# State-space stage of a hybrid encoder step: running sums and spread roots from a split operand

## The chip, the cores and the metric

The kernel is one inference step of a one-layer hybrid encoder and runs on one core of a Trainium2 chip. The metric is the device time of one execution in microseconds (us); lower is better. The core has TensorE (PE in the profile; its weight loads are shown apart as PEld), VectorE (DVE), ScalarE (ACT), GpSimd (POOL) and SyncE (SP, here only a queue of transfers). Everything is float32. The type `F32R` names float32 data that was rounded for a faster product on TensorE. A product of two full float32 tiles is one call in the kernel and shows in the trace as two weight loads and two MATMUL records; a product of `F32R` tiles shows as one load and one record.

## The reference, cut to what matters

The state-space branch works on 32 heads in 8 groups of 4, over 1,024 prompt positions and 8 samples of 16. The part that the change touches is the running sum of the decay rates in each chunk and the normalisation over each group's 256 columns.

```python
def ssd_scan(xh, a, bm, cm, h0):
    ...
    def step(h, inp):
        xc, ac, bc, cc = inp
        ...
        acum = jnp.cumsum(ac.astype(jnp.float32), axis=1)
        seg = acum[:, :, None] - acum[:, None, :]
        decay = jnp.exp(jnp.where(causal, seg, -jnp.inf))
        cb = jnp.einsum("blgn,bsgn->blsg", cc, bc)
        y = jnp.einsum("blsgr,bsgrp->blgrp", cb[..., None] * decay, xc)
        y = y + jnp.einsum("blgn,bgrpn->blgrp", cc, h) * jnp.exp(acum)[..., None]
        ...
def ssd_branch(...):
    ...
    y = y * jax.nn.silu(z.astype(jnp.float32)).reshape(y.shape)
    y = y.reshape(b, T, SSM_GROUPS, GROUP_NORM_DIM)
    y = y * lax.rsqrt(jnp.mean(y * y, axis=-1, keepdims=True) + EPS)
    ...
```

## The kernel before

The kernel runs in phases, one after the other. Projections come first, then `ssd_groups` (from 915 to 1,452 us of the trace), then attention, the merge of the branches, and the long expert part. Only `ssd_groups` is changed.

**Tiling.** All 1,152 positions are cut into nine chunks of 128 (`NT` is 9; the last chunk holds the samples). `over_groups` visits the eight groups in order; groups 2 to 7 are a hardware loop over pairs. Within a group, every engine's program walks over steps c = 0 to 8, written out by hand, and semaphores alone tie the engines together. There is no scheduler.

**TensorE in one step** does, in this order:

- `prepare` for the next chunk: two transposes of x (L760), one of b (L761), the product of b and c (L762), and then the running sums `psA` (L767): for each of the four heads of the group, a [128, 128] stationary operand that is one column of `vg` (the decay rates) repeated 128 times, against the triangular matrix `tri` as the moving operand;
- in steps 0 to 3 a part of the sample states of the group before (`states`, L821), in step 4 its `variances` (L830, nine products with one moving column each);
- in steps 0, 1, 3, 5, 6 and 7 a block of 24 products for the branch gates (`gates`, L779), which are already rounded split products of 384 columns;
- in steps 5 and 6 `spread` of the group before (L842): the reciprocal roots `rs`, one column for each chunk, are repeated as the stationary operand against the identity, so that every partition gets all roots in `psR`; eight products in step 5 and one in step 6;
- `scan` of the present chunk (L801 to L808).

So each group has 36 products at L767 and, for the group before, 9 at L842. In steps 2, 4 and 8 there is no gate block. Step 8 goes from L767 straight into `scan`, step 4 from L767 to L830.

**VectorE** copies a group's decay vectors into `vg` in step 4 of the group before (`decays_of`, L1026), adds the mask to the running sums (`before_scan`, L1041), takes the reciprocal of the roots in step 5 (`reciprocals`, L1000) and multiplies by the spread roots in steps 6 and 7 (`normalize`, L1010). At the end of the phase the last group's variances, roots and spread follow with nothing beside them.

**ScalarE** takes the two exponentials of the running sums (L880, L883) and the root (L911).

Of the kernel before, what the change touches and what calls it, by code (L numbers as in the profile page):

```python
# [11 lines left out]
P = 128  # L12
# [5 lines left out]
NT = T // P  # L18
# [20 lines left out]
G, R = 8, 4  # L39
# [13 lines left out]
F32 = mybir.dt.float32  # L53
F32R = mybir.dt.float32r
U32 = mybir.dt.uint32
ALU = mybir.AluOpType
ACT = mybir.ActivationFunctionType
AX = mybir.AxisListType
ds = bass.ds
START = 1  # L60
# [33 lines left out]
def open_(nc, ctx):  # L94


    held = []

    def clear():
        if held:  # L100
            nc.clear_and_free_semaphores(held)
            nc.all_engine_barrier()
    ctx.callback(clear)

    def sb(name, shape, dt=F32):
        return ctx.enter_context(nc.sbuf_tensor(name, shape, dt))

    def pb(name, shape):
        return ctx.enter_context(nc.psum_tensor(name, shape, F32))

    def sem(name, n=None, at=START):
        got = [nc.alloc_semaphore(name if n is None else f"{name}{i}") for i in range(n or 1)]
        held.extend(got)
        for s in got:
            if at:

                starter = (nc.gpsimd, nc.vector, nc.scalar, nc.sync)[s.num % 4]
                starter.sem_inc(s, at)
        return got[0] if n is None else got
    return sb, pb, sem  # L120
# [503 lines left out]
def ssd_groups(nc, io, per, scr, vec, h):  # L624
# [8 lines left out]
    with ExitStack() as ctx:  # L633
        sb, pb, sem = open_(nc, ctx)
        xT, bT, cT, zT = sb("sd_xT", [P, 2, 2, T]), sb("sd_bT", [P, 2, T]), sb("sd_cT", [P, 2, T]), sb("sd_zT", [P, 2, T])
        h0 = sb("sd_h0", [P, NB, W])
        hp = sb("sd_h", [P, W])
        vg = sb("sd_vec", [P, 2, 4, NT, R])
        skip, gain = sb("sd_skip", [P, G, 2]), sb("sd_gain", [P, G, 2])
        sg = sb("sd_skip_gain", [P, 2, 2, 2])  # L640

        y, rs = sb("sd_y", [P, 2, 2, T]), sb("sd_rs", [P, NT])
# [10 lines left out]
        psA = pb("sd_psA", [P, 512])  # L653
        psY = pb("sd_psY", [P, 2, 512])
        psR = pb("sd_psR", [P, 2, 512])
# [7 lines left out]
        vg_ready = sem("sd_vg", 2)  # L663
# [4 lines left out]
        sq_r, sum_r, var_r, root_r, rec_r, spread_r, used_r = (sem("sd_" + n) for n in ("sqr", "sumr", "varr", "rootr", "recr", "spreadr", "usedr"))  # L668
        y_out, y_st, hs_st, hp_st = sem("sd_yout", 2), sem("sd_yst", 2), sem("sd_hsst"), sem("sd_hpst")
        yg_r = sem("sd_yg")  # L670
        chain = sem("sd_chain")
        block = begin(nc, ctx)
        ident, ones = per["const"][:, C_ID:C_ID + P], per["const"][:, C_ONE:C_ONE + P]
        tri = [per["const"][:, C_TRI + n * P:C_TRI + (n + 1) * P] for n in range(2)]
# [72 lines left out]
        def _(pe):  # L747
            mm = nc.tensor.matmul

            def prepare(i, s, c):  # L750

                q, u, ms, at = chunk(i, s, c)
                if c == 0:
                    pe.wait_ge(x_in[s], i * 64 + 64 + START)
                    pe.wait_ge(vg_ready[s], i + 1 + START)
                pe.wait_ge(xdt_r[q], u + START)
                pe.wait_ge(bk_r[q], u + START)
                pe.wait_ge(mt_r[q], u + START)
                for j in range(2):
                    nc.tensor.transpose(psT[:, q, j * P:(j + 1) * P], xT[:, s, j, at], ident)  # L760
                nc.tensor.transpose(psT[:, q, 2 * P:3 * P], bT[:, s, at], ident)  # L761
                mm(psT[:, q, 3 * P:4 * P], bT[:, s, at], cT[:, s, at], start=True, stop=True).then_inc(tr[q], 1)  # L762
                pq, n = previous(i, s, c)
                pe.wait_ge(seg_r[pq], n + START)
                pe.wait_ge(ea_r[pq], n + START)
                for r in range(R):
                    last = mm(psA[:, r * P:(r + 1) * P], vg[:, s, 0, c, r:r + 1].to_broadcast([P, P]), tri[ms], start=True, stop=True)  # L767
                last.then_inc(cum[q], 1)

            def gates(i, s, n):  # L770
# [62 lines left out]
            def spread(i, s, first, end):  # L833

                g = i * 2 + s
                pe.wait_ge(rec_r, g + 1 + START)
                for n in range(first, end):
                    a, w = COLS[n]
                    if n >= 2:
                        pe.wait_ge(used_r, g * NV + n - 1 + START)  # L840
                    for t in range(w // P):
                        last = mm(psR[:, n % 2, t * P:(t + 1) * P], rs[:, a // P + t:a // P + t + 1].to_broadcast([P, P]), ident, start=True, stop=True)  # L842
                    last.then_inc(spread_r, 1)

            def group(i, s, before, nxt):
                for c in range(NT):
# [10 lines left out]
                        spread(*before, *SPREAD[c])  # L857
                    scan(i, s, c)

            prepare(0, 0, 0)  # L860
            over_groups(pe, group)
            for p in range(PAIRS):
# [130 lines left out]
        def _(dve):  # L993
            v = nc.vector
            PER = 2 * (2 + (LAST - 1))

            def reciprocals(i, s):
                g = i * 2 + s
                dve.wait_ge(root_r, g + 1 + START)
                v.reciprocal(rs[:], rs[:]).then_inc(rec_r, 1)  # L1000

            def normalize(i, s, n):
                g = i * 2 + s
# [19 lines left out]
                v.tensor_tensor(sq[:, 0], sq[:, 0], sq[:, 1], ALU.add).then_inc(sum_r, 1)  # L1023

            def decays_of(i, s):
                v.tensor_copy(vg[:, s].rearrange("p k t r -> p (k t r)"), vec[:, ds(i * 2 + s, 1)].rearrange("p g k t r -> p (g k t r)")).then_inc(vg_ready[s], 1)  # L1026

            def scalars_of(ch, i, s):
                g = i * 2 + s
# [84 lines left out]
            def group(i, s, before, nxt):  # L1114
                ch = Steps(dve, chain, PER, i, before=2 + s * PER // 2)
                for c in range(NT):
# [24 lines left out]
                    if c == LAST:  # L1141
                        gated(i, s)

            dve.wait_ge(small, 32 + START)
            decays_of(0, 0)
            scalars_of(Steps(dve, chain), 0, 0)
# [1579 lines left out]
```

## Time and profile before

| | |
|---|---|
| Time, median of 3 runs | 4880.63 us (4875.52 to 4882.52) |
| Profiled execution, its own time | 4877.16 us |
| Span of its trace | 4875.0 us |
| PE busy | 4501.8 us, 92% |
| DVE busy | 3520.9 us, 72% |
| ACT busy | 1814.5 us, 37% |
| POOL busy | 1519.1 us, 31% |
| Mean granted TensorE clock | 0.961 |

The span runs from the first to the last instruction; the profiled execution's own time is 2.2 us longer, and the median of the runs is 3.5 us above that. Busy shares are of the whole kernel, and the stages differ, so the state-space stage has to be read from windows of its own. MATMUL records overlap each other, because the time of a record holds its passage through the array. What one record costs the engine is the distance from its start to the next one's start, not its duration.

### The profile page before, as it was taken

Reading aid. Unit: us, or ns where it says so; the run is one execution under the profiler, and the core shown is the slowest. Engines: PE = TensorE matmul, PEld = TensorE weight load, DVE = VectorE, ACT = ScalarE, POOL = GpSimd, SP = SyncE. Lnnn points to the kernel's source line nnn. Section 1 sums busy time; section 2 is a strip of 40 time slices with the busy share of each in tenths; the row PEclk is TensorE's granted clock in tenths of the full one; section 3 lists DMA queues with packets and bytes.
Section 4 is the critical chain, followed back from the end, with each engine's and each line's share of the span. In section 5 each row is a group of like instructions: output and inputs, shape, how many; then the busy total and the mean of one; then the engine's idle time right before and its main releaser. Section 6 shows DMA issues by size and latency. Waiting matters only on the chain. (4 is left out here: it accounts for less than half of the span.)

```text
span 4875.0 us, 82654 instructions
## 1 busy us (share of the span) xinstructions
PE 4501.8 (92%) x28695; PEld 4177.5 (86%) x28695; DVE 3520.9 (72%) x6718; ACT 1814.5 (37%) x3800; POOL 1519.1 (31%) x1358
## 2 busy tenths in 40 slices
PE   7999999799989899969885779999999999999996
PEld 5999999799976598968874669999999999999995
DVE  3101555476754323447999979999999999999998
ACT  3111333244435531234444963333333333333332
POOL 0000000011210000000000017777777777777773
PEclk8999999899988899989997999999999999999998
DMA  4332222344433244338995569999999999999996
GB/s 164 107 137 96 87 89 84 129 141 142 138 115 62 68 161 168 140 124 306 352 329 199 207 235 367 359 378 372 371 370 375 375 370 362 372 380 377 377 371 247
DMA packets 351143, 1170.28 MB, mean 240 GB/s; under 512 B 40160, under 2 KB 91808, under 8 KB 344608
## 3 DMA queue, kind: packets, MB, share of 16 engines
q0 software_dynamic: 147456, 536.94, 29.3%
q1 hardware_dynamic: 160544, 483.06, 27.7%
q10 hardware_dynamic: 43008, 148.53, 8.1%
q8 instruction: 78, 1.28, 0.1%
q14 instruction: 57, 0.47, 0.0%
HBM read 971.20 MB, written 197.46 MB: 240 GB/s over the span
## 5 line engine op out<-in xcount | busy, mean ns | idle before, releaser
L2280 POOL DMA_INDIRECT ex_vr<-in_expert_v,ex_at x512 | 637.8, 1246 | 231.8 <-issue 154.3
L2278 POOL DMA_INDIRECT ex_ur<-scr_u_rows,ex_at x512 | 569.5, 1112 | 277.2 <-issue 118.1
L2467 DVE SCALAR_TENSOR_TENSOR ex_acc_rows<-ex_vr,ex_wt,ex_acc_rows 128x1024 f32<-128x1024 f32 x512 | 648.9, 1277 | 1.0 <-DMA ex_vr<-in_expert_v,ex_at 0.3
L2459 DVE SCALAR_TENSOR_TENSOR ex_ur<-ex_ur,h_rows 128x1024 f32<-128x1024 f32 x512 | 616.0, 1217 | 32.0 <-DMA ex_ur<-scr_u_rows,ex_at 30.8
L2272 POOL COPY ex_at<-picked_at 128x4 uint32 x128 | 96.5, 754 | 1465.5 <-POOLq L125 1465.0
L990 POOL TENSOR_TENSOR sd_cts<-sd_cT,sd_ea 128x512 f32<-128x512 f32 x72 | 98.6, 1369 | 1261.2 <-ACT sd_ea L880 1261.2
L2290 PE MATMUL ex_ps<-hd_hi,ex_u_hi 128*128 128x320 f32 x2048 | 469.5, 310 | 19.9 <-PEq L125 16.4
L2290 PE MATMUL ex_ps<-hd_lo,ex_u_hi 128*128 128x320 f32 x2048 | 469.3, 311 | 0.0
L2290 PE MATMUL ex_ps<-hd_hi,ex_u_lo 128*128 128x320 f32 x2048 | 468.5, 310 | 0.0
L2381 ACT ACTIVATE ex_gel<-ex_dot 128x1 f32<-128x1 f32 x512 | 103.7, 203 | 897.4 <-DVE ex_ur L2459 897.3
L479 DVE TENSOR_TENSOR pr_w_lo<-pr_w,pr_w_hi 128x1024 fp32r<-128x1024 f32 x56 | 68.6, 1226 | 487.8 <-ACT pr_w_hi L475 487.8
L2290 PEld LDWEIGHTS ex_ps<-hd_hi,ex_u_hi 128*128 128x128 f32 x2048 | 343.6, 189 | 20.6 <-issue 17.7
L2310 PE MATMUL ex_pv<-ex_g_hi,ex_v_hi 128*128 128x320 f32 x1024 | 329.1, 321 | 21.3 <-DVE ex_acc L2453 20.7
L2290 PEld LDWEIGHTS ex_ps<-hd_lo,ex_u_hi 128*128 128x128 f32 x2048 | 344.8, 189 | 0.0
L2290 PEld LDWEIGHTS ex_ps<-hd_hi,ex_u_lo 128*128 128x128 f32 x2048 | 344.1, 189 | 0.0
L331 PE MATMUL pr_ps<-h_hi,pr_w_hi 128*128 128x384 f32 x1392 | 320.7, 338 | 13.1 <-DVE h_lo L304 9.9
L331 PE MATMUL pr_ps<-h_lo,pr_w_hi 128*128 128x384 f32 x1392 | 317.8, 336 | 0.0
L331 PE MATMUL pr_ps<-h_hi,pr_w_lo 128*128 128x384 f32 x1392 | 317.6, 335 | 0.0
L2310 PE MATMUL ex_pv<-ex_g_lo,ex_v_hi 128*128 128x320 f32 x1024 | 316.8, 309 | 0.0
L2310 PE MATMUL ex_pv<-ex_g_hi,ex_v_lo 128*128 128x320 f32 x1024 | 315.3, 308 | 0.0
L331 PEld LDWEIGHTS pr_ps<-h_hi,pr_w_hi 128*128 128x128 f32 x1392 | 248.1, 189 | 18.7 <-issue 15.0
L331 PEld LDWEIGHTS pr_ps<-h_lo,pr_w_hi 128*128 128x128 f32 x1392 | 249.7, 189 | 0.0
(363 smaller groups left out, 11130.1 us busy)
## 6 DMA issues: line engine op xcount, KB each, us to landing
pk_raw_u<-in_expert_u SPq DMA_DIRECT2D x128, 512.0 KB, 6.5
scr_u_rows<-pk_rows_u ACTq DMA_DIRECT2D x128, 512.0 KB, 6.2
ex_u<-in_expert_u SPq DMA_DIRECT2D x128, 512.0 KB, 6.7
ex_v<-in_expert_v SPq DMA_DIRECT2D x128, 512.0 KB, 8.2
scr_gate<-gt_stage SPq DMA_DIRECT2D x10, 4096.0 KB, 12.6
ex_gate<-scr_gate SPq DMA_DIRECT2D x32, 1280.0 KB, 8.8
pr_w<-in_w_main SPq DMA_DIRECT2D x58, 512.0 KB, 4.6
scr_xbc<-pr_out ACTq DMA_DIRECT2D x32, 576.0 KB, 3.8
```

Of the source, the lines that this page charges most:

```text
L331: last = nc.tensor.matmul(ps[:, c, 0:CW], w[a][:, k], x[b][:, k, c * CW:(c + 1) * CW], start=(k == 0 and (a, b) == SPLIT[0]), stop=(k == k ...
L479: nc.vector.tensor_tensor(w2[1][:, s], w[:, s], w2[0][:, s].bitcast(F32), ALU.subtract).then_inc(w_lo[s], 1)
L990: nc.gpsimd.tensor_tensor(cts[:, q], cT[:, s, at].unsqueeze(1).to_broadcast([P, R, P]), ea[:, q], ALU.mult).then_inc(cts_r[q], 1)
L2272: nc.gpsimd.tensor_copy(at_now[:, h], at[:, :, ds(b * 2 + h, 1)].rearrange("p s j -> p (s j)")).then_inc(now_r, 1)
L2278: nc.gpsimd.indirect_dma_start(out=ur[:, s], out_offset=None, in_=scr["u_rows"], in_offset=by).then_inc(ur_in[s], 16)
L2280: nc.gpsimd.indirect_dma_start(out=vr[:, s], out_offset=None, in_=io["expert_v"].rearrange("j i d -> (j i) d"), in_offset=by).then_inc(vr_ ...
L2290: last = nc.tensor.matmul(ps[:, c, 0:HW], u2[x][:, e, k], hd[y][:, k, c * HW:(c + 1) * HW], start=(k == 0 and (x, y) == SPLIT[0]), stop=(k ...
L2310: last = nc.tensor.matmul(pv[:, 0:HW], v2[x][:, e, d * P:(d + 1) * P], g2[y][:, r, e, c * HW:(c + 1) * HW], start=(e == 0 and (x, y) == SP ...
L2381: nc.scalar.activation(gel[:, m:m + 1], dot[:, m:m + 1], ACT.Gelu_apprx_tanh).then_inc(gel_r, 1)
L2459: v.scalar_tensor_tensor(out=ur[:, s], in0=ur[:, s], scalar=1.0, in1=rows[:, s], op0=ALU.mult, op1=ALU.mult, accum_out=dot[:, m:m + 1]).th ...
L2467: v.scalar_tensor_tensor(out=acc_g[:, s], in0=vr[:, s], scalar=wt[:, m:m + 1], in1=acc_g[:, s], op0=ALU.mult, op1=ALU.add).then_inc(row_r[ ...
```

## The change

The running sums and the spread roots are made by `F32R` products. The operand that is not exact is split: a rounded part (`rate[0]`, `root[0]`) and the rest (`rate[1]`, `root[1]`), which VectorE makes with a cast and a subtraction. The triangular matrix and the identity hold only zeros and ones, and are cast once at the start of the stage (`tri_r`, `ident_r`). Each call at L767 and L842 becomes two, accumulating in the same place. On VectorE `decays_of` and `reciprocals` get two more instructions each, each of which waits for the one before it by a semaphore; PE's wait for `vg_ready` and for `rec_r` now ends with the last of them. PE waits once for the three casts of the start.

```diff
--- before.py
+++ after.py
@@ -636,6 +636,10 @@
         hp = sb("sd_h", [P, W])
         vg = sb("sd_vec", [P, 2, 4, NT, R])
+
+        rate = [sb("sd_rate_" + n, [P, 2, NT, R], F32R) for n in ("hi", "lo")]
+        tri_r, ident_r = sb("sd_tri_r", [P, 2, P], F32R), sb("sd_ident_r", [P, P], F32R)
+        root = [sb("sd_root_" + n, [P, NT], F32R) for n in ("hi", "lo")]
         skip, gain = sb("sd_skip", [P, G, 2]), sb("sd_gain", [P, G, 2])
         sg = sb("sd_skip_gain", [P, 2, 2, 2])
 
@@ -668,7 +672,7 @@
         sq_r, sum_r, var_r, root_r, rec_r, spread_r, used_r = (sem("sd_" + n) for n in ("sqr", "sumr", "varr", "rootr", "recr", "spreadr", "usedr"))
         y_out, y_st, hs_st, hp_st = sem("sd_yout", 2), sem("sd_yst", 2), sem("sd_hsst"), sem("sd_hpst")
         yg_r = sem("sd_yg")
-        chain = sem("sd_chain")
+        chain, exact_r, copy_r, rate_hi, root_hi = (sem("sd_" + n) for n in ("chain", "exactr", "copyr", "ratehi", "roothi"))
         block = begin(nc, ctx)
         ident, ones = per["const"][:, C_ID:C_ID + P], per["const"][:, C_ONE:C_ONE + P]
         tri = [per["const"][:, C_TRI + n * P:C_TRI + (n + 1) * P] for n in range(2)]
@@ -764,7 +768,8 @@
                 pe.wait_ge(seg_r[pq], n + START)
                 pe.wait_ge(ea_r[pq], n + START)
                 for r in range(R):
-                    last = mm(psA[:, r * P:(r + 1) * P], vg[:, s, 0, c, r:r + 1].to_broadcast([P, P]), tri[ms], start=True, stop=True)
+                    for n, part in enumerate(rate):
+                        last = mm(psA[:, r * P:(r + 1) * P], part[:, s, c, r:r + 1].to_broadcast([P, P]), tri_r[:, ms], start=(n == 0), stop=(n == 1))
                 last.then_inc(cum[q], 1)
 
             def gates(i, s, n):
@@ -839,7 +844,8 @@
                     if n >= 2:
                         pe.wait_ge(used_r, g * NV + n - 1 + START)
                     for t in range(w // P):
-                        last = mm(psR[:, n % 2, t * P:(t + 1) * P], rs[:, a // P + t:a // P + t + 1].to_broadcast([P, P]), ident, start=True, stop=True)
+                        for half, part in enumerate(root):
+                            last = mm(psR[:, n % 2, t * P:(t + 1) * P], part[:, a // P + t:a // P + t + 1].to_broadcast([P, P]), ident_r[:], start=(half == 0), stop=(half == 1))
                     last.then_inc(spread_r, 1)
 
             def group(i, s, before, nxt):
@@ -857,6 +863,7 @@
                         spread(*before, *SPREAD[c])
                     scan(i, s, c)
 
+            pe.wait_ge(exact_r, 3 + START)
             prepare(0, 0, 0)
             over_groups(pe, group)
             for p in range(PAIRS):
@@ -997,7 +1004,11 @@
             def reciprocals(i, s):
                 g = i * 2 + s
                 dve.wait_ge(root_r, g + 1 + START)
-                v.reciprocal(rs[:], rs[:]).then_inc(rec_r, 1)
+                v.reciprocal(rs[:], rs[:]).then_inc(root_hi, 1)
+                dve.wait_ge(root_hi, g * 2 + 1 + START)
+                v.tensor_copy(root[0][:], rs[:]).then_inc(root_hi, 1)
+                dve.wait_ge(root_hi, g * 2 + 2 + START)
+                v.tensor_tensor(root[1][:], rs[:], root[0][:].bitcast(F32), ALU.subtract).then_inc(rec_r, 1)
 
             def normalize(i, s, n):
                 g = i * 2 + s
@@ -1023,7 +1034,12 @@
                 v.tensor_tensor(sq[:, 0], sq[:, 0], sq[:, 1], ALU.add).then_inc(sum_r, 1)
 
             def decays_of(i, s):
-                v.tensor_copy(vg[:, s].rearrange("p k t r -> p (k t r)"), vec[:, ds(i * 2 + s, 1)].rearrange("p g k t r -> p (g k t r)")).then_inc(vg_ready[s], 1)
+                g = i * 2 + s
+                v.tensor_copy(vg[:, s].rearrange("p k t r -> p (k t r)"), vec[:, ds(g, 1)].rearrange("p g k t r -> p (g k t r)")).then_inc(copy_r, 1)
+                dve.wait_ge(copy_r, g + 1 + START)
+                v.tensor_copy(rate[0][:, s], vg[:, s, 0]).then_inc(rate_hi, 1)
+                dve.wait_ge(rate_hi, g + 1 + START)
+                v.tensor_tensor(rate[1][:, s], vg[:, s, 0], rate[0][:, s].bitcast(F32), ALU.subtract).then_inc(vg_ready[s], 1)
 
             def scalars_of(ch, i, s):
                 g = i * 2 + s
@@ -1141,6 +1157,9 @@
                     if c == LAST:
                         gated(i, s)
 
+            for n in range(2):
+                v.tensor_copy(tri_r[:, n], tri[n]).then_inc(exact_r, 1)
+            v.tensor_copy(ident_r[:], ident).then_inc(exact_r, 1)
             dve.wait_ge(small, 32 + START)
             decays_of(0, 0)
             scalars_of(Steps(dve, chain), 0, 0)
```

PE's program in step 4 of the first group that has a group before it, from the transposes of `prepare` to the first one-column product. Before, `const` is the table that holds `tri`, and `x3` stands for three more calls of the same kind:

```order
L761 MATMUL sd_psT<-const,sd_bT 128x128
L762 MATMUL sd_psT<-sd_cT,sd_bT 128x128
L767 MATMUL sd_psA<-const,sd_vec 128x128 [waits fr_hi,fr_normed]
L767 MATMUL sd_psA<-const,sd_vec 128x128 x3
L830 MATMUL sd_psR<-const,sd_zT 128x1 [waits sd_stater,sd_sumr]
```

The same place of the changed program:

```order
L765 MATMUL sd_psT<-const,sd_bT 128x128
L766 MATMUL sd_psT<-sd_cT,sd_bT 128x128
L772 MATMUL sd_psA<-sd_tri_r,sd_rate_hi 128x128 [waits fr_hi,fr_normed]
L772 MATMUL sd_psA<-sd_tri_r,sd_rate_lo 128x128
L772 MATMUL sd_psA<-sd_tri_r,sd_rate_hi 128x128
L772 MATMUL sd_psA<-sd_tri_r,sd_rate_lo 128x128
L772 MATMUL sd_psA<-sd_tri_r,sd_rate_hi 128x128
L772 MATMUL sd_psA<-sd_tri_r,sd_rate_lo 128x128
L772 MATMUL sd_psA<-sd_tri_r,sd_rate_hi 128x128
L772 MATMUL sd_psA<-sd_tri_r,sd_rate_lo 128x128
L835 MATMUL sd_psR<-const,sd_zT 128x1 [waits sd_stater,sd_sumr]
```

Four calls have become eight, with the same waits around them; nothing else has moved on this engine.

VectorE's program in steps 4 and 5 of the same group, before:

```order
L1026 COPY sd_vec<-decay_vec 128x144
L1058 TENSOR_TENSOR sd_seg<-sd_seg,sd_psT 128x512 [waits pr_conv1,fr_spread,fr_lo]
L1000 RECIPROCAL sd_rs<-sd_rs 128x9 [waits sd_rootr]
L1058 TENSOR_TENSOR sd_seg<-sd_seg,sd_psT 128x512 [waits pr_silu0,fr_turned,fr_chain]
```

and in the changed program, where L1074 is what L1058 was:

```order
L1038 COPY sd_vec<-decay_vec 128x144
L1040 CAST sd_rate_hi<-sd_vec 128x36 [waits sd_copyr]
L1042 TENSOR_TENSOR sd_rate_lo<-sd_vec,sd_rate_hi 128x36 [waits sd_ratehi]
L1074 TENSOR_TENSOR sd_seg<-sd_seg,sd_psT 128x512 [waits pr_conv1,fr_spread,fr_lo]
L1007 RECIPROCAL sd_rs<-sd_rs 128x9 [waits sd_rootr]
L1009 CAST sd_root_hi<-sd_rs 128x9 [waits sd_roothi]
L1011 TENSOR_TENSOR sd_root_lo<-sd_rs,sd_root_hi 128x9 [waits sd_roothi]
L1074 TENSOR_TENSOR sd_seg<-sd_seg,sd_psT 128x512 [waits pr_silu0,fr_turned,fr_chain]
```

The four new instructions stand ahead of the masked product of the same step.

## Rows read from the trace of the kernel before

**Rows 1.** The page, part 1: busy time of each engine over the whole span.

```profile
PE 4501.8 (92%) x28695; PEld 4177.5 (86%) x28695; DVE 3520.9 (72%) x6718; ACT 1814.5 (37%) x3800; POOL 1519.1 (31%) x1358
```

**Rows 2.** Windows: us, busy PE, PEld, DVE, ACT, POOL (instructions), PEclk, DMA share, GB/s.

```profile
965.00:1031.00 66.00, 65.95 (x544) 61.15 (x543) 45.08 (x95) 29.10 (x75) 11.60 (x9) 1.00 0.36 126
...
1163.00:1229.00 66.00, 63.38 (x500) 58.63 (x501) 43.90 (x88) 29.20 (x74) 12.42 (x9) 0.95 0.41 138
```

**Rows 3.** Groups by line and shape, 915 to 1,470 us.

```profile
L767 PE MATMUL sd_psA<-const,sd_vec 128*128 128x128 f32 x576 | 79.3, 282 | 3.2 <-ACT sd_ea L880 3.2
...
L842 PE MATMUL sd_psR<-const,sd_rs 128*128 128x128 f32 x144 | 20.7, 295 | 0.6 <-DVE sd_rs L1000 0.6
...
L1090 DVE COPY sd_ea_own<-sd_ea 128x32 f32<-128x32 f32 x8 | 1.4, 180 | 0.0
```

**Rows 4.** Timeline of weight loads, step 8 of a group (start us, us).

```profile
1043.18 0.97 PEld L767 LDWEIGHTS sd_psA<-const,sd_vec 128*128 128x128 f32 x8
1044.27 0.83 PEld L801 LDWEIGHTS sd_psY<-sd_cts,sd_h 128*64 128x64 f32 x13
```

**Rows 5.** Timeline of weight loads, step 4: one-column products, then the scan.

```profile
1015.41 1.75 PEld L830 LDWEIGHTS sd_psR<-const,sd_zT 128*128 128x128 f32 x15
1017.18 0.20 PEld L803 LDWEIGHTS sd_psY<-sd_cts,sd_h 128*64 128x64 f32 x4
```

**Rows 6.** Timeline of MATMUL records in the expert part, F32R operands.

```profile
3005.86 0.22 PE L2301 MATMUL ex_kept_late<-ex_g_hi,ex_v_hi 128*128 128x128 f32 x1
3005.91 0.45 PE L2302 MATMUL ex_kept<-ex_g_hi,ex_v_hi 128*128 128x512 f32 x1
3006.20 0.22 PE L2301 MATMUL ex_kept_late<-ex_g_lo,ex_v_hi 128*128 128x128 f32 x1
```

**Rows 7.** Timeline of the weight loads at the same place.

```profile
3005.86 0.19 PEld L2302 LDWEIGHTS ex_kept<-ex_g_hi,ex_v_hi 128*128 128x128 f32 x1
3005.97 0.19 PEld L2301 LDWEIGHTS ex_kept_late<-ex_g_lo,ex_v_hi 128*128 128x128 f32 x1
```

**Rows 8.** Line L2301: duration ns min/median/max of its records.

```profile
L2301 PE MATMUL ex_kept_late<-ex_g_hi,ex_v_hi x512: 221/223/447, 2916.6 to 4819.1; 128*128 128x128 f32 x171
```

**Rows 9.** Timeline of VectorE, steps 4 and 5 of a group.

```profile
1016.65 0.22 DVE L1026 COPY sd_vec<-decay_vec 128x144 f32<-128x144 f32 x1
1018.80 0.69 DVE L1058 TENSOR_TENSOR sd_seg<-sd_seg,sd_psT 128x512 f32<-128x512 f32 x1 [1.93 <-ACT sd_seg L883]
1019.41 0.42 DVE L1084 TENSOR_TENSOR sd_h<-sd_h,sd_ea 128x256 f32<-128x256 f32 x1
1019.86 0.42 DVE L1085 TENSOR_TENSOR sd_h<-sd_h,sd_psY 128x256 f32<-128x256 f32 x1
...
1021.98 0.20 DVE L1000 RECIPROCAL sd_rs<-sd_rs 128x9 f32<-128x9 f32 x1
1025.55 0.69 DVE L1058 TENSOR_TENSOR sd_seg<-sd_seg,sd_psT 128x512 f32<-128x512 f32 x1 [3.36 <-ACT sd_seg L883]
```

**Rows 10.** Timeline: the spread of the same step on TensorE.

```profile
1024.24 1.93 PEld L842 LDWEIGHTS sd_psR<-const,sd_rs 128*128 128x128 f32 x16
```

**Rows 11.** Timeline: the first products of the stage.

```profile
920.91 0.23 DVE L1026 COPY sd_vec<-decay_vec 128x144 f32<-128x144 f32 x1 [15.78 <-DMA sd_gain<-in_ssm_g]
...
921.25 0.66 PE L760 MATMUL sd_psT<-const,sd_xT 128*128 128x128 f32 x2 [24.18 <-DVE sd_vec L1026]
```

**Rows 12.** Timeline of weight loads in the stage's tail.

```profile
1440.33 3.91 PEld L830 LDWEIGHTS sd_psR<-const,sd_zT 128*128 128x128 f32 x18 [1.63 <-issue]
1444.93 4.08 PEld L842 LDWEIGHTS sd_psR<-const,sd_rs 128*128 128x128 f32 x18 [0.70 <-DVE sd_rs L1000]
```

**Rows 13.** Windows: first L808 to first L779 in two step 5s, and a low stretch.

```profile
1018.26:1020.16 1.90, 1.90 (x18) 1.80 (x16) 1.32 (x3) 1.87 (x4) 0.70 (x1) 1.00 0.87 236
1211.16:1214.44 3.28, 3.28 (x17) 3.07 (x16) 1.96 (x5) 2.08 (x4) 0.71 (x1) 0.56 0.91 223
...
1211.60:1215.00 3.40, 3.40 (x17) 3.22 (x16) 2.14 (x6) 1.64 (x3) 0.27 (x1) 0.50 0.91 270
```

## The prediction

> **What bounds the kernel now.** I read the page first. TensorE is the busiest engine of the whole span, 92% against 72% for VectorE [rows 1], but that is a mean over stages. So the next view is the windows of the changed stage, cut at the length of one group. Of 66 us TensorE is busy for 65.95, VectorE for 45.08 and ScalarE for 29.10 [rows 2]: whatever TensorE's program takes is the time of the stage, and the other engines have 21 us of room and more. A busy record is not the cost of a record, though, since records overlap. The question of this change is the distance between starts, and for that the timelines are read. In the same stretch the second group shown has a clock of 0.95 instead of 1.00, and that will matter below [rows 2].
>
> **The products on TensorE.** L767 has 576 records and L842 144 [rows 3]: 288 and 72 calls of two records each. The changed program has twice the calls, and a call of `F32R` operands is one load and one record, so 720 records stay 720. What is one worth before and after?
>
> Before: eight loads of L767 in a row take 0.97 us, of which the last one's own 0.19 us is taken off and the rest divided by seven, 0.111 us from start to start [rows 4]. What sets the 0.111? The products at L830 have the same 128x128 stationary tile, but one moving column. Fifteen loads take 1.75 us, so (1.75 - 0.19) / 14 = 0.111 us as well [rows 5]. With 128 times fewer columns to stream the distance is the same. It is the weight load that sets the distance, and the streaming lies under it.
>
> After: a rounded record of 128 columns lasts 223 ns [rows 8] where the 32-bit one lasts 282 in the mean, 275 for most [rows 3]. Its stream is some 0.053 us shorter, half of what the same columns take now: in the expert part a record with 512 columns starts 0.05 to 0.06 us behind such a short one [rows 6]. If streaming set the distance, 720 records would give back 720 x 0.056 = 40 us. But the load has to come first. In that same place a rounded load starts 0.11 us behind the load before it [rows 7], its own record is 0.19 us as everywhere, and the pair of records takes 0.34 us from 3005.86 to 3006.20 [rows 6]. A 512-column stream is four times 0.053, 0.21 us, so of the 0.34 some 0.13 is left for the short record, and that is a load of 0.11 and little more, not a stream of 0.055. A rounded load costs what a 32-bit load costs. I take 0.111 us for each of the 720 records: 0 us gained.
>
> The Trainium skill, page "TensorE: Matmul & The Clock Gate", section "Weight-path perf modes", says that loads of 128 columns are made about twice as fast by a mode that is switched on for types other than FP32. Whether a rounded float32 counts as one, it does not say. By that rule the distance would fall towards 0.055 us and the sum by up to 40 us. The loads 0.11 us apart speak against it. The same page, in "Back-to-back issue gap", gives about 81 ns for each pair of load and product at 128 columns; by it the sum would fall by 720 x 0.03, about 22 us.
>
> **The end of a burst.** One thing does get shorter. Where a burst of these products is followed by `scan`, whose many waits keep its first load from being pulled ahead, that load starts after the last stream has ended. Behind L767 it starts at 1044.27, and the last load of the burst at 1043.18 + 0.97 - 0.19 = 1043.96: 0.31 us [rows 4]. Behind the one-column products the same distance is 1017.18 - (1015.41 + 1.75 - 0.19) = 0.21 us [rows 5]. The 0.10 us between them is the last stream of 128 columns, and a rounded one is half of it, so 0.053 us come back each time. By the program this happens at nine bursts of L767 (step 8 of seven groups, steps 2 and 4 of the first) and at fourteen of L842 (steps 5 and 6, seven groups): 23 x 0.053 = 1.2 us gained. Elsewhere the next load is already pulled ahead, and nothing is gained.
>
> **VectorE.** Each group gets a cast and a subtraction of 36 elements and the same of 9. A copy of 32 elements takes 180 ns [rows 3], the copy of 144 0.22 and the reciprocal of nine 0.20 us [rows 9], so I price each new one at 0.18. A dependent instruction starts 0.45 us behind one of 0.42, so a wait on the instruction just before costs 0.03 [rows 9]. That is 2 x 0.21 = 0.42 us at each place. In step 4 the next instruction, L1058, has waited 1.93 us for ScalarE; in step 5 it has waited 3.36 [rows 9]. Both cover the 0.42. Behind the reciprocal TensorE waits for `rec_r`: the reciprocal ends at 1022.18, the spread's first load is at 1024.24 [rows 9, 10], since a gate block stands between. Of 2.06 us of room 0.42 are used. So this costs nothing in seven groups; with the cover gone it would be 7 x 0.42 = 2.9 us at each of the two places, 5.9 together.
>
> It is bare in two places. At the start VectorE's copy into `vg` releases TensorE's first product, which had stood idle 24.18 us until then [rows 11]. The two added instructions come ahead: +0.42. The clock is low there, and the last short stream gives back about 0.1, so +0.3. The three casts and PE's new wait for them cost nothing, since VectorE idles 15.78 us before that copy [rows 11]. In the tail L842 waits directly for the reciprocal, 0.70 us idle [rows 12]: again +0.42 - 0.1 = +0.3. The loads there are (3.91 - 0.34) / 17 = 0.21 us apart for one moving column [rows 12], with 0.34 as the load's own time at that clock, so at the low clock too the load sets the distance, and the rest of the tail stays. Together +0.6 us.
>
> **The clock.** The stretch of 1211.60 to 1215.00 was granted 0.50, that is 1.2 GHz instead of 2.4, although TensorE was busy throughout [rows 13]; ahead of it lay a burst of L767 and the one-column products of step 4. The same stretch of program, from L808 to the first gate product, took 3.28 us there and 1.90 in another group [rows 13]. That is 1.4 us, and with the slow first gate products about 1.6. One step 4 in seven fell. In the changed kernel the L767 burst ahead of it streams half as much in the same time, so the array works less. How that is judged the rows don't say, only that such a place can fall. I bound it by none more (0) and by the other six step 4s and eight step 8s, whose sample products are small too (14 x 1.6 = 22 us). One to two more, near the row of one in seven, are my value: +2.5 us.
>
> **The sum.** 0 - 1.2 + 0.6 + 2.5 = +1.9 us. Against the profiled execution's own 4877.16 us that is 4879.1. The median of the runs stood 3.5 us above that execution, so I forecast 4882.5 us. The likeliest case's own range is 4876 to 4889: 22 us of clock is not in it, but three or four more low stretches are, and the spread of the runs, 7 us.
>
> **The rivals.**
>
> *Rounded loads are quicker in an unbroken row.* The only rounded short record in the trace alternates with long ones, so eight of them in a row are not seen. If the distance goes to the 0.055 us of the streams, 40 us go: 4881 - 40 = 4841 us. If it goes half way, 20 us. For it: a record's length does fall, by 52 ns. Against it: the pair of 0.34 us, in which the load was not hidden although it had only a short stream to fit under. Chance 0.06, most of it nearer to half way, 4861. It is also what the skill's two rules would do, and their chance is this one.
>
> *The clock falls in most groups (slower).* The mechanism is the one above, at steps 4 and 8. Six more low stretches of 1.6 us each make 9.6, and from there it decides; all fourteen give 4881 + 22 = 4903 us, and ten 4897. For it: the one step 4 that fell while busy. Against it: six that did not, and step 8s which are at 1.00 in rows 2. Chance 0.09.
>
> *The load isn't hidden under a short stream (slower).* If the next load had to wait until a rounded record has streamed, a record would cost 0.111 + 0.055 = 0.166 us, and 720 of them 40 us more: 4921 us. But then the pair in the expert part would take two loads and two streams, 0.22 + 0.27 = 0.49 us, and it takes 0.34. Chance 0.02.
>
> *The change doesn't do what it says.* It is the forecast itself: the products become cheaper in the array, and the array was not what was waited for. A lost cover on VectorE would add 5.9 us and leaves the case within 0.2%.
>
> **How the numbers follow.** Of this kernel a measurement can tell about 0.2%, 9.8 us, from no change. The forecast has 0.83, all of it within 0.2%, but for a rest of 0.01 beyond it upwards. Faster: 0.06. Slower: 0.09 + 0.02, of which 0.01 may stay under the bound, and that rest: 0.11. Same: 0.83. The range has to leave out no more than 0.2. The forecast's own case holds 0.83 in 4876 to 4889, nearly all of it; since that is just enough I let it reach to 4872 for the smallest gains of the first rival, and to 4892 for six low stretches.
>
> **What would show it.** Right: in the profile after, eight loads of the rounded sums still take 0.97 us; the records' mean is near 0.223; TensorE's load before `scan` starts 0.26 us behind the burst's last load instead of 0.31; a group's window is 66 us still; VectorE's idle before the masked product is 0.4 us less. The stage's start to tail differs by under 3 us plus 1.6 for each added stretch at 0.50. Wrong: the loads are 0.055 or 0.08 us apart and the windows shrink by 3 to 5 us each; or PEclk under 1.00 in most windows.

## The result and the profile after

The changed kernel takes 4889.98 us in the median of 20 runs (4875.17 to 4906.51), the kernel before 4881.37 us (20 runs, 4873.28 to 4893.16). The ratio is 1.0019 with a 95% interval of 1.0011 to 1.0027: slower by some 9 us, at the very edge of what I had called measurable.

The page of the changed kernel, first its span and part 1 (for [rows 1]):

```profile
span 4883.1 us, 82702 instructions
...
PE 4509.2 (92%) x28695; PEld 4188.0 (86%) x28695; DVE 3526.1 (72%) x6753; ACT 1813.5 (37%) x3800; POOL 1508.7 (31%) x1358
```

TensorE executes as many records as before, 28,695, and is busy 7.4 us longer. Three of the windows of the stage, with the columns of [rows 2]:

```profile
965.00:1031.00 66.00, 65.94 (x533) 61.19 (x533) 44.11 (x95) 29.07 (x74) 11.60 (x9) 0.97 0.36 126
1031.00:1097.00 66.00, 65.94 (x531) 61.36 (x530) 47.06 (x100) 29.39 (x76) 12.07 (x9) 0.97 0.42 140
1097.00:1163.00 66.00, 65.94 (x530) 61.40 (x529) 47.07 (x99) 30.58 (x80) 13.07 (x10) 0.97 0.40 140
```

The column to read is the seventh, PEclk. It was 1.00 in these windows before and is 0.97 now, and so it is in the three from 1,229 to 1,426 us. A window of 66 us at 0.97 holds one stretch of 3.4 us at 0.50. Below I call such a stretch a fall. The window between, 1,163 to 1,229 us, reads 0.95 in both kernels: it holds the end of a loop turn, with an idle gap and a low stretch behind it, and one step 4 that fell in both [rows 13]. Where the falls lie, the timeline of TensorE shows. The 18 one-column records of step 4 end at 1016.76, and from the product behind the scan on the same kinds of record last longer:

```profile
1012.71 0.70 PE L813 MATMUL sd_psY<-sd_xe,sd_bk 128*128 128x256 f32 x2
...
1014.64 2.12 PE L835 MATMUL sd_psR<-const,sd_zT 128*128 128x1 f32 x18
...
1017.76 1.22 PE L813 MATMUL sd_psY<-sd_xe,sd_bk 128*128 128x256 f32 x2
```

The stretch from 1017.79 to 1021.20 is granted 0.50 (1.2 GHz), and TensorE is busy in all of it, 3.41 us of 3.41:

```profile
1017.79:1021.20 3.41, 3.41 (x15) 3.13 (x15) 2.05 (x5) 2.00 (x4) 0.63 (x1) 0.50 0.95 351
```

In the seven step 4s inside the stage this happens seven times; before, once [rows 13].

The weight loads of the sums in step 8, for [rows 4]:

```profile
1044.45 0.19 PEld L772 LDWEIGHTS sd_psA<-sd_tri_r,sd_rate_hi 128*128 128x128 f32 x1
...
1045.23 0.19 PEld L772 LDWEIGHTS sd_psA<-sd_tri_r,sd_rate_lo 128*128 128x128 f32 x1
1045.49 1.03 PEld L806 LDWEIGHTS sd_psY<-sd_cts,sd_h 128*64 128x64 f32 x18
```

Eight loads run from 1044.45 to 1045.42, 0.97 us as before, 0.111 us apart. The scan's first load follows the last one by 0.26 us instead of 0.31.

VectorE in step 4, for [rows 9]:

```profile
1016.12 0.22 DVE L1038 COPY sd_vec<-decay_vec 128x144 f32<-128x144 f32 x1
1016.38 0.18 DVE L1040 CAST sd_rate_hi<-sd_vec 128x36 fp32r<-128x36 f32 x1
1016.60 0.20 DVE L1042 TENSOR_TENSOR sd_rate_lo<-sd_vec,sd_rate_hi 128x36 fp32r<-128x36 f32 x1
1018.27 0.69 DVE L1074 TENSOR_TENSOR sd_seg<-sd_seg,sd_psT 128x512 f32<-128x512 f32 x1 [1.47 <-ACT sd_seg L890]
```

The two new instructions take 0.18 and 0.20 us and stand in time in which VectorE waited for ScalarE anyway: 1.93 us of it before, 1.47 now. In step 5 the same wait goes from 3.36 to 2.95 us.

### The profile page after: what moved, and what is told of

It reads as the page before. It is cut to its first block and busy times, and to the rows that moved or that the text cites. A ratio compares the mean times of both kernels' runs of the same rounds, so it can differ in the third digit from the quotient of the medians.

```text
span 4883.1 us, 82702 instructions
## 1 busy us (share of the span) xinstructions
PE 4509.2 (92%) x28695; PEld 4188.0 (86%) x28695; DVE 3526.1 (72%) x6753; ACT 1813.5 (37%) x3800; POOL 1508.7 (31%) x1358
## 5 line engine op out<-in xcount | busy, mean ns | idle before, releaser
L2299 POOL DMA_INDIRECT ex_vr<-in_expert_v,ex_at x512 | 622.1, 1215 | 237.1 <-issue 153.8
L2329 PE MATMUL ex_pv<-ex_g_hi,ex_v_hi 128*128 128x320 f32 x1024 | 328.8, 321 | 22.5 <-DVE ex_acc L2472 21.7
```

What stands on the lines that cost most here:

```text
L2299: nc.gpsimd.indirect_dma_start(out=vr[:, s], out_offset=None, in_=io["expert_v"].rearrange("j i d -> (j i) d"), in_offset=by).then_inc(vr_ ...
L2329: last = nc.tensor.matmul(pv[:, 0:HW], v2[x][:, e, d * P:(d + 1) * P], g2[y][:, r, e, c * HW:(c + 1) * HW], start=(e == 0 and (x, y) == SP ...
```

## The experiments

All ratios are to the kernel before, measured beside each kernel, with their 95% intervals; a ratio can differ a little from the quotient of the two medians that the text gives. The "stage" is the distance from the start of the first transpose record to the start of the last spread record of the profile: 921.25 to 1448.89, 527.6 us, before; 919.45 to 1459.81, 540.4 us, in the changed kernel. The last column counts the step 4s with a fall, of the seven inside the stage. All times of the stage are of one profile per kernel.

| kernel | ratio | stage, us | step 4s with a fall, of 7 |
|---|---|---|---|
| before | | 527.6 | 1 |
| changed | 1.0019 (1.0011 to 1.0027) | 540.4 | 7 |
| e1 sums only | 1.0028 (1.0017 to 1.0040) | 540.1 | 6 |
| e2 roots only | 0.9998 (0.9986 to 1.0009) | 526.1 | 0 |
| e3 splits only | 1.0007 (0.9997 to 1.0016) | 530.0 | 0 |
| e4 wide sums | 1.0020 (1.0010 to 1.0029) | 539.7 | 5 |
| e5 wide variances | 1.0001 (0.9989 to 1.0013) | 528.8 | 0 |
| e6 the same, from the kernel before | 0.9985 (0.9973 to 0.9998) | 525.7 | 0 |
| e7 half-width 32-bit sums | 1.0015 (1.0004 to 1.0025) | 536.4 | 5 |
| e8 first product only | 0.9961 (0.9948 to 0.9975) | 518.6 | 2 |
| e9 longer groups | 1.0030 (1.0017 to 1.0043) | 545.7 | 4 |
| e10 changed, again | 1.0026 (1.0013 to 1.0039) | 540.3 | 7 |
| e11 as e6, again | 1.0004 (0.9992 to 1.0016) | 528.5 | 0 |
| e12 e5 with a pad | 0.9995 (0.9982 to 1.0009) | 525.2 | 0 |

The table shows the main thing already: there is a group of kernels at 1.0015 and above, whose stage is 536 us or longer and has a fall in five to seven of the seven step 4s, and a group within 0.15% of before with none. e8 and e9 change the amount of work. The timed runs bear the profiles out: the granted clock of the whole kernel, averaged over a kernel's runs, is 0.9571 for the changed kernel and 0.9562 to 0.9580 for e10, e1, e7 and e4; it is 0.9589 to 0.9604 for the kernels without a fall, and 0.9589 to 0.9595 for the kernel before measured beside them in e1 to e12.

Two readings need care. The stage scatters from profile to profile: e6 and e11 are the same kernel, with 525.7 and 528.5 us. They differ at the start, at the turn of the loop and in the tail, where TensorE sits idle at times. So a difference under 3 us between two stages shows nothing by itself. The length of a group, from one burst of one-column products to the next, scatters less: for the first two groups it is 62.95 and 62.96 us in e6, 62.95 and 62.97 in e11.

**e1, e2, e3: which part costs.** The first keeps only the sums' half of the change, the second only the roots' half. The third makes all the splits and waits for them, but multiplies as before:

```diff
-                    for n, part in enumerate(rate):
-                        last = mm(psA[:, r * P:(r + 1) * P], part[:, s, c, r:r + 1].to_broadcast([P, P]), tri_r[:, ms], start=(n == 0), stop=(n == 1))
+                    last = mm(psA[:, r * P:(r + 1) * P], vg[:, s, 0, c, r:r + 1].to_broadcast([P, P]), tri[ms], start=True, stop=True)
```

> Only the running sums are rounded split products; the spread roots are the 32-bit products of before. Theory 1, the clock (in the profile after, the stretch behind step 4 is granted 0.5 in all seven groups, before in one): the burst that stands ahead of the one-column products of step 4 is the one of the sums, so this kernel has nearly the whole loss, +7 to +10 us, and about seven low stretches in the stage. Theory 2, the two dependent instructions on VectorE at each place cost time: about half the loss, +4. Theory 3, the spread's products are what costs: no change.

> Only the spread roots are rounded split products; the running sums are the 32-bit products of before. Theory 1, the clock: these products stand behind long gate blocks in steps 5 and 6 and no one-column products follow, so no stretch falls because of them: within 2 us of the kernel before, if anything 0.5 us less (14 ends of a burst by 0.053 us, against 0.3 us in the tail). Theory 2: +4. Theory 3: +8.

> VectorE makes the rounded parts, the rests and the casts, and TensorE waits for them as in the changed kernel, but multiplies the 32-bit operands of before; the rounded parts are used by nobody. Theory 1, the clock: +0.8 us (0.4 at the start and 0.4 in the tail), one or two low stretches in the stage. Theory 2: the whole loss, +8 us.

Measured: 4892.75, 4877.49 and 4880.96 us against 4878.36 us. e1 has six falls of seven; its interval and the changed kernel's overlap, so the sums' products carry the loss and the falls. The roots' products cost nothing that can be measured. VectorE's added instructions are not it: e3 has every one of them and no fall. Its groups are longer, though, 63.21 and 63.23 us where the kernel before has 62.85 and 62.93. e12 comes back to that.

**e4: as the prediction had it, the short streams let the clock fall. Make them long again.** Each rounded product streams the triangular matrix twice, where there is room:

```diff
                     for n, part in enumerate(rate):
-                        last = mm(psA[:, r * P:(r + 1) * P], part[:, s, c, r:r + 1].to_broadcast([P, P]), tri_r[:, ms], start=(n == 0), stop=(n == 1))
+                        w = min(2, R - r)
+                        last = mm(psA[:, r * P:(r + w) * P].rearrange("p (w l) -> p w l", w=w), part[:, s, c, r:r + 1].to_broadcast([P, P]),
+                                  tri_r[:, ms].unsqueeze(1).to_broadcast([P, w, P]), start=(n == 0), stop=(n == 1), skip_group_check=True)
```

> The changed kernel, but each rounded product of the sums streams the triangular matrix twice, 256 columns in place of 128, over the next head's place too, which that head's first product then overwrites; the outputs are the same. In the last head it is 128 columns. Loads and records are as many as in the changed kernel. Theory 1, the clock: the stream lies under the load, so it costs no time, the array works as much as before the change, and the low stretches go back to one or two: 8 us less than the changed kernel, level with the kernel before. Theories 2 and 3, or a price for rounded products as such: as long as the changed kernel, +8, or longer.

Measured: 4886.38 us against 4878.36, ratio 1.0020, falls in five step 4s of seven. The records did stream 256 columns, by the answer for the line (duration in ns, min/median/max, then first and last start):

```profile
L773 PE MATMUL sd_psA<-sd_tri_r,sd_rate_hi x288: 220/279/561, 920.9 to 1430.1; 128*128 128x256 f32 x144
```

So theory 1 failed as it stood. By its own reckoning the streams of three of the four heads were again as long as before the change, and the falls stayed.

**e5, e6: the other side of the place, the one-column products.** They are 18 loads in a row with next to nothing to stream. I let them stream 128 columns of ones:

```diff
-                    last = mm(psR[:, 0, c:c + 1], sq[:, 0, c * P:(c + 1) * P], ones[:, 0:1], start=True, stop=True)
+                    last = mm(psR[:, 0, c:c + P], sq[:, 0, c * P:(c + 1) * P], ones, start=True, stop=True, skip_group_check=True)
```

> The changed kernel, but each of the nine one-column products of step 4 streams all 128 columns of the table of ones instead of one; each later product overwrites the columns that are not wanted, and the outputs are the same. Loads and records are as many, the stream lies under the load. Theory A (the stretch of low work that lets the clock fall is the one-column products, and the rounded sums ahead of them only tip it): no low stretch at step 4 in any group, about 9 us less than the changed kernel, 4880. Theory B (rounded records themselves are what lets the clock fall, whatever follows): still five to seven low stretches in the stage and no gain.

> The kernel before, with the one-column products widened in the same way. Theory A: no low stretch at step 4; level with the kernel before to 2 us less, as many as that kernel has such stretches (one in its profile). Theory B: level.

The changed kernel with it has no fall at step 4, and 4887.27 us against 4884.58, ratio 1.0001. The stage shrinks from 540.4 to 528.8 us. Timeline of the widened kernel:

```profile
1014.46 2.22 PE L835 MATMUL sd_psR<-const,sd_zT 128*128 128x128 f32 x18
...
1077.57 2.22 PE L835 MATMUL sd_psR<-const,sd_zT 128*128 128x128 f32 x18
...
1140.70 2.22 PE L835 MATMUL sd_psR<-const,sd_zT 128*128 128x128 f32 x18
```

The 18 records are as close as with one column, the load hides the stream. The groups are 63.11 and 63.13 us long. In the changed kernel the same burst starts at 1014.64, 1079.30 and 1143.97, so 64.66 and 64.67 us. A fall thus costs 1.5 us. Applied to the kernel before, the widening measured 0.9985 and, again in e11, 1.0004: a gain that didn't repeat. Its groups are 62.95 us long where the kernel before has 62.85 and 62.93, so the widening itself costs 0.1 us a group or less.

**e7: short streams without rounding.** The sums stay 32-bit products but stream 64 columns:

```diff
-                    last = mm(psA[:, r * P:(r + 1) * P], vg[:, s, 0, c, r:r + 1].to_broadcast([P, P]), tri[ms], start=True, stop=True)
+                    last = mm(psA[:, r * P:r * P + P // 2], vg[:, s, 0, c, r:r + 1].to_broadcast([P, P]), tri[ms][:, 0:P // 2], start=True, stop=True)
```

> The kernel before with 32-bit sums that stream only 64 columns of the triangular matrix; the other half of the running sums is left out (a constant from the start of the stage stands there). A record streams as long as a rounded one of 128 columns. Theory S (short streams tip the clock, as I predicted, against which the wide sums of the fourth experiment speak): a low stretch at step 4 of most groups and +5 to +10 us. Theory T (it is the rounded type of the records that tips it): one or two low stretches, and within 2 us of the kernel before, 1 us less by the shorter ends of bursts.

Measured: 4894.63 us against 4884.58, ratio 1.0015, falls in five step 4s of seven. No rounded record is in this burst, so theory T alone fails too. Halving the streams of 32-bit records is enough (e7); doubling the streams of rounded ones is not enough to undo it (e4). Two explanations of e4 are left and neither was tested: its last head, right ahead of the one-column products, still streams 128 rounded columns, or a rounded column counts for less than a 32-bit one. So the burst of the sums is shown to be what tips step 4, but not by which property.

**e8: what a record costs when it is gone.**

```diff
-                    for n, part in enumerate(rate):
-                        last = mm(psA[:, r * P:(r + 1) * P], part[:, s, c, r:r + 1].to_broadcast([P, P]), tri_r[:, ms], start=(n == 0), stop=(n == 1))
+                    last = mm(psA[:, r * P:(r + 1) * P], rate[0][:, s, c, r:r + 1].to_broadcast([P, P]), tri_r[:, ms], start=True, stop=True)
```

> The changed kernel without the second product of the sums: the rest of the rates is left out, and each head's running sums are one rounded product. 288 records and loads fewer. If each costs 0.111 us of TensorE's time and TensorE sets the stage's time: 32 us less than the changed kernel, and 24 less than before if the low stretches stay. If the loads are hidden under something else, less than 16.

Measured: 4871.27 us against 4884.58, ratio 0.9961. Against the changed kernel's ratio that is 0.58% or 28 us less. The stage itself is 21.7 us shorter. Of that, five falls fewer are 7.5 us. The rest, some 14 us, is under the 16 that I had named for hidden loads: a group without a fall is 61.2 us long against 63.1 in e2 and e5, so of the 36 x 0.111 = 4.0 us of a group's missing records only 1.9 come back. One of its windows:

```profile
1031.00:1097.00 66.00, 64.14 (x528) 59.02 (x527) 48.29 (x106) 30.23 (x76) 12.81 (x9) 1.00 0.42 144
```

TensorE now idles 1.9 us in a window where before it idled 0.05. The answer on what it waits for, 930 to 1,430 us (us in total, times, longest):

```profile
PE sd_psR L825 <- ACT sd_bkb L901: 10.8, 8, 4.1
...
PE sd_psF L783 <- ACT sd_gate_out L930: 5.8, 6, 1.0
```

ScalarE's row scaling and its copies of the gate products come up behind it. A record's 0.111 us is TensorE's price, but a burst that is 0.45 us shorter runs into the next engine, although that engine is busy under half of the time.

**e9, e10: do the falls chain?** In the changed kernel, groups with a fall follow each other without a break. A fall might stretch a group to just the length at which the next step 4 falls again.

```diff
+                    for _ in range(4 if c == 2 else 0):
+                        mm(psY[:, q, 256:512], bk[:, q], xe[:, q], start=True, stop=True)
                     mm(psY[:, q, 256:512], bk[:, q], xe[:, q], start=True, stop=True).then_inc(s_r[q], 1)
```

> The changed kernel with the 32-bit product of step 2 into the chunk's new state made five times over instead of once (the outputs are the same), which lengthens each group by 4 x 0.43 = 1.7 us of dense work, as much as a low stretch costs. In the profiles a group without a low stretch takes 63.1 us and one with it 64.7 to 64.9, and such groups follow each other. Theory L (the falls chain: a fall stretches the group to just the length at which the next step 4 meets a fall again): the chain breaks, since a group with a fall is now 66.4 us; at most three falls at step 4, and 4882 + 14 + 3 = 4899 us. Theory M (every step 4 falls on its own account): seven falls, 4890 + 14 = 4904 us.

> The changed kernel once more, beside the others on one chip: +8 to +9 us against the kernel before, and five or more falls at step 4, if the profile of its first measurement was no accident.

e10 repeats the first measurement: 4894.85 us against 4880.01, falls in seven step 4s of seven. Its ratio of 1.0026 is 12.7 us (6 to 19), more than the 8 to 9 that I expected, but the two intervals overlap. e9 takes 4898.19 us, 3.3 more than e10, and falls in four step 4s of seven: the first, second, fourth and seventh. Its groups with a fall are 66.1 us long (the burst starts at 1017.68 and 1083.78), so the added work is 1.4 us a group or 11 us in all. With three falls fewer some 7 us are left, and the stage is 5.5 us longer than in e10. The count of four lies between the theories and is one profile: the length of the group has a say, but a chain is not shown.

A chain isn't needed either. At the first of the seven step 4s no earlier fall has moved anything, and it fell in all six profiles with rounded sums and one-column products behind them (changed, e1, e4, e8, e9, e10) and in none of the other eight. Nor does a fall start at a fixed record: in the changed kernel it starts 3.15, 3.35 and 3.53 us behind the first one-column record in the first three groups, in e9 3.47 and 2.22 us, and in the third group not at all. So the moment at which a step 4 comes seems to matter too. How much of the step from one fall to seven is of that kind was not tested: the kernel before with longer groups was not run.

**e11, e12: the best forms.**

> The kernel before with the widened products of step 4, once more. If the gain of its first measurement (ratio 0.9985) is real: 3 to 7 us less than the kernel before, and no fall at step 4. If it was scatter: within 2 us.

> The changed kernel with the widened products of step 4 and an unused tile of 1912 bytes per partition behind the new tiles, so that the tiles declared after them stand 4096 bytes further on than before the change instead of 2184. In the traces of all kernels with the new tiles, also of the one that multiplies the 32-bit operands as before, the gate products start 176.5 ns apart (mean of some 1040 distances), before the change 174.2. Theory P (the place of the gate weights in memory costs the 2.3 ns, 1152 x 2.3 = 2.7 us): they go back to 174.2, and a group without a low stretch takes 62.9 instead of 63.1 us. Theory Q (it comes with something else that the change does): 176.5 stays. Either way no fall at step 4, and within 3 us of the kernel before.

e11 took 4883.99 us against 4880.01, ratio 1.0004, and has no fall: the gain of e6 was scatter. e12 is e5 with one line more:

```diff
+        pad = sb("sd_pad", [P, (4096 - 2184) // 4])
```

The gate products have the same operands in all kernels. From the second load of a block to the twenty-second, twenty distances, before:

```profile
1020.24 0.19 PEld L779 LDWEIGHTS sd_psF<-h_lo,sd_gate_w_hi 128*128 128x128 f32 x1
...
1023.72 0.19 PEld L779 LDWEIGHTS sd_psF<-h_hi,sd_gate_w_hi 128*128 128x128 f32 x1
```

in e3, with the new tiles and the old products:

```profile
1022.60 0.19 PEld L783 LDWEIGHTS sd_psF<-h_lo,sd_gate_w_hi 128*128 128x128 f32 x1
...
1026.14 0.19 PEld L783 LDWEIGHTS sd_psF<-h_hi,sd_gate_w_hi 128*128 128x128 f32 x1
```

and in e12:

```profile
1021.07 0.19 PEld L785 LDWEIGHTS sd_psF<-h_lo,sd_gate_w_hi 128*128 128x128 f32 x1
...
1024.55 0.19 PEld L785 LDWEIGHTS sd_psF<-h_hi,sd_gate_w_hi 128*128 128x128 f32 x1
```

3.48 us, 3.54 us, and 3.48 us again. Over the whole stage the means, from start to start of the gate records, are 174.2, 176.6 and 174.0 ns. All nine kernels with the new tiles and no pad have 176.5 or 176.6; the other three without the tiles (e6, e7, e11) have 174.0 to 174.5. The first two groups of e12 take 62.80 us each, those of e5 63.11 and 63.13. Theory P holds: 2184 bytes of new tiles moved the tiles behind them, the gate weights among them, to a place that costs 2.3 ns in each gate product, and an unused tile takes it back. Other distances than these two were not tried. The stage is 525.2 us, 2.4 us under the kernel before, of which 1.5 are that profile's one fall; e6 has 525.7. The time is 4883.44 us against 4886.99, ratio 0.9995 with 1 inside the interval. No form of this change is shown to beat the kernel before. e8 is shorter, but it leaves out the rest of the rates.

## Why the prediction was right or wrong

The measured time, 4889.98, lies in the range of 4872 to 4892, near its upper end, and outside the likeliest case's own 4876 to 4889. The ratio's middle, 0.19%, is in the case "within 0.2%", and its interval shows that the kernel is slower. What happened is not my likeliest case but the second rival's mechanism, falls in most groups, at its smallest size. The range holds it only because I had let it reach to 4892 "for six low stretches". It is partly luck, too: the same kernel measured again, e10, took 4894.85 us, outside the range and with a ratio beyond 0.2%. And a sign that I had named for being wrong came true: PEclk is under 1.00 in every window of the groups.

- **720 records for 720, none cheaper** (0 us): right. The loads are 0.111 us apart, and the rival of quicker rounded loads is out. The Trainium skill (page "TensorE: Matmul & The Clock Gate", section "Weight-path perf modes") has a faster loading of weights for types other than FP32. On rounded float32 no run here shows it: the distance of its loads is that of the 32-bit ones. A sign that I named was wrong: I expected records of 0.223 us, and their median is 274 ns. They start before their own load is done (in step 8 a record starts at 1044.48, its load runs from 1044.45 to 1044.64), so part of the wait for the load seems to lie in the record. The distance between loads was the thing to read, not the duration.
- **Ends of bursts** (-1.2 us): the mechanism is right, 0.26 instead of 0.31 us. Two such ends per group are what e2 has and e3 has not, with the same tiles: its first two groups are 63.11 and 63.12 us long against 63.21 and 63.23, so 0.1 us for the two as priced. The other nine places were not measured by themselves.
- **VectorE hidden in the groups** (0 us): right. The cover shrank from 1.93 to 1.47 us and from 3.36 to 2.95, and e3, with all of VectorE's new work, is within 0.1% of before.
- **Bare at the start and in the tail** (+0.6 us): the mechanism is right, and the size is 0.96. The 0.1 that I took off in each place for a shorter last stream does not show. TensorE's first product starts 0.89 us behind the start of the copy into `vg` where before it was 0.34, and the first spread record waits 1.02 us for VectorE instead of 0.61:

```profile
1456.07 0.47 PE L848 MATMUL sd_psR<-sd_ident_r,sd_root_hi 128*128 128x128 f32 x1 [1.02 <-DVE sd_root_lo L1011]
```

- **The clock** (+2.5 us): this is the step that failed. I priced one to two more falls "near the row of one in seven". There were six more, so that all seven step 4s fell, 6 x 1.5 = 9 us. The price of one fall was right, 1.5 us against 1.6. The count was not: I gave it to the second rival with a chance of 0.09, whose place, step 4, is what happened, with six more falls, the number from which I had said that it decides. One in seven was the rate under the old work; I let it stand as an estimate for a burst with half the streaming. And my reason was too simple. Short streams do it (e7), but longer rounded ones don't prevent it (e4), and it needs the one-column products behind (e5). Step 8, which I had counted for the bound, fell neither before nor after.
- **Not in the sum at all:** the new tiles moved the gate weights, 1,152 products by 2.3 ns, 2.7 us.

With what was measured the sum is 0 - 1.2 + 1.0 + 9 + 2.7 = 11.5 us, where the 1.0 is the 0.55 of the start and the 0.41 of the tail, and the -1.2 is the forecast's. The 0.55 lies ahead of the stage's first record, so 10.9 of it are in the stage, which grew by 12.7. About 1 us of the rest is at the stage's start: the kernel before was granted 1.00 from 924.9 to 928.2 us there, the changed one 0.50 throughout. That is not shown to come from the change, since e6 and e11, one kernel, differ in the same way and by 0.9 us up to the first burst. The two profiles' spans differ by 8.1 us and the medians by 8.6. So outside the stage, where the change touches nothing, the changed kernel's profile is 4.6 us shorter; why is open.

## What to carry to other kernels

Cheaper arithmetic gained nothing here, where 128-column weight loads set the distance between records: compare with a product that has one moving column before changing the type. Look next at what stands before and behind: a stretch of loads with little to stream may be at the edge of losing the clock, and a change that only thins the work can tip it in every turn of a loop. Streaming more columns under the one-column products' loads cost 0.1 us a group at most and took the falls away. And tiles that a change adds move those declared after them, so measure a control with the new tiles and the old work. And before a stage's time is compared between two profiles, see how far two profiles of one kernel lie apart: here 2.8 us.

## What the runs showed of the hardware that I had not expected

- TensorE's clock was granted 0.50 for 3.4 us although the engine had been busy without a break. With eighteen one-column records behind eight rounded ones it did so in 14 of 14 step 4s of two profiles of the changed kernel and in 6 of 7 of e1.
- Rounded products of 384 columns start 174.0 to 174.5 or 176.5 to 176.6 ns apart, depending on where their tiles lie; a shift of 4096 bytes was neutral, one of 2184 bytes was not.
- The time of a MATMUL record seems to hold the wait for its own load: in e7 the first half-width record of a burst lasts 222 ns and those behind it 275, with the same work.
